# Hybrid decoder step: exact waits around the down projection, squares signalled per bank pair, a tail on three engines

**Profiler page.** The page is one execution under the profiler, slowest core; times in us unless marked ns, Lnnn a source line. Parts: engine busy times, 40 slices in busy tenths (PEclk is TensorE's granted clock), DMA queues, the critical chain, the costliest instruction groups (busy, mean ns, idle before and its releaser), DMA issues.

```text
span 3289.3 us, 56785 instructions
## 1 busy us (share of the span) xinstructions
PE 3105.5 (94%) x21865; PEld 2864.8 (87%) x21865; DVE 1104.5 (34%) x1862; ACT 1118.1 (34%) x2060; POOL 1121.8 (34%) x911
## 2 busy tenths in 40 slices
PE   8999998998797887998899999999999999999998
PEld 7999776767675555998899999999999999999997
DVE  3154100027333565013433232323333234444344
ACT  4222221225233366223533333333333333333333
POOL 2444333224000022334444434434434434343332
PEclk9999999968898899999999999999999999999999
DMA  6333223231544300432322222222222222222233
GB/s 186 83 82 81 76 74 109 56 88 39 102 118 135 55 1 15 158 129 89 101 80 83 83 81 82 83 81 81 83 83 80 83 76 80 80 83 77 77 122 114
DMA packets 385734, 285.25 MB, mean 87 GB/s; under 512 B 95549, under 2 KB 321949, under 8 KB 384270
## 3 DMA queue, kind: packets, MB, share of 16 engines
q1 hardware_dynamic: 382152, 275.50, 29.7%
q10 hardware_dynamic: 3472, 8.26, 0.7%
HBM read 259.98 MB, written 31.97 MB: 89 GB/s over the span
## 4 chain that ended last, share of the span: by engine, by line
PE 71%; issue 14%; POOL 5%; ACT 4%; DVE 4%; SPq 1%; POOLq 0%; DMA 0%; DVEq 0%; ACTq 0%
PE ps L2162 17%; PE ps L1634 11%; PE ps L1636 11%; PE ps L1635 11%; PE ps L2081 5%; POOL w_lo L1508 5%; PE ps L1615 1%; PE ps L2040 1%; ACT scores_p L906 1%; PE ps L1957 1%; PE ps L1694 1%; PE ps L2006 1%; PE ps L1695 1%; PE ps L1696 1%; SPq L524 1%
## 5 line engine op out<-in xcount | busy, mean ns | idle before, releaser
L1580 POOL TENSOR_TENSOR w_lo<-w_raw,w_hi 128x512 fp32r<-128x512 f32 x572 | 738.6, 1292 | 1156.0 <-ACT w_hi L998 656.6
L1634 PE MATMUL ps<-hT_hi,w_hi 128*128 128x288 f32 x3520 | 1047.2, 297 | 3.4 <-DVE ffn_xr L1435 2.8
L1635 PE MATMUL ps<-hT_lo,w_hi 128*128 128x288 f32 x3520 | 1040.2, 296 | 0.0
L1636 PE MATMUL ps<-hT_hi,w_lo 128*128 128x288 f32 x3520 | 1036.7, 295 | 0.0
L1634 PEld LDWEIGHTS ps<-hT_hi,w_hi 128*128 128x128 f32 x3520 | 661.3, 188 | 5.1 <-POOL w_lo L1580 3.0
L1636 PEld LDWEIGHTS ps<-hT_hi,w_lo 128*128 128x128 f32 x3520 | 664.4, 189 | 0.0
L1635 PEld LDWEIGHTS ps<-hT_lo,w_hi 128*128 128x128 f32 x3520 | 662.4, 188 | 0.0
L998 ACT ACTIVATE w_hi<-w_raw 128x512 fp32r<-128x512 f32 x336 | 213.6, 636 | 716.4 <-PE ps L1636 716.4
L1508 POOL TENSOR_TENSOR w_lo<-w_raw,w_hi 128x512 fp32r<-128x512 f32 x176 | 233.3, 1326 | 396.8 <-ACT w_hi L701 396.8
L701 ACT ACTIVATE w_hi<-w_raw 128x512 fp32r<-128x512 f32 x250 | 158.2, 634 | 617.1 <-PE ps L1636 215.3
L684 DVE TENSOR_TENSOR act_lo<-ffn_act_T,act_hi 128x576 fp32r<-128x576 f32 x172 | 220.2, 1281 | 328.6 <-ACT act_hi L677 328.6
(11 more groups left out here) (370 smaller groups left out, 3885.1 us busy)
## 6 DMA issues: line engine op xcount, KB each, us to landing
w_raw<-in_ffn_w_gate SPq DMA_DIRECT2D x172, 256.0 KB, 2.8
w_raw<-in_ffn_w_up SPq DMA_DIRECT2D x172, 256.0 KB, 2.8
w_raw<-in_ffn_w_down SPq DMA_DIRECT2D x172, 256.0 KB, 2.6
w_raw<-in_w_in SPq DMA_DIRECT2D x144, 256.0 KB, 2.7
w_raw<-in_w_out SPq DMA_DIRECT2D x64, 256.0 KB, 2.8
w_raw<-in_w_in SPq DMA_DIRECT2D x64, 128.0 KB, 2.7
cmp_rows<-in_cache_kv SPq DMA_DIRECT2D x64, 128.0 KB, 3.1
kv_rows<-in_cache_kv SPq DMA_DIRECT2D x32, 256.0 KB
```

What stands on the lines that cost most here:

```text
L1580: pool.tensor_tensor(w_lo[:, u % 2, :], w_raw[:, u % 4, :], w_hi[:, u % 2, :].bitcast(F32), ALU.subtract).then_inc(lo_done, 1)
L1634: pe.matmul(o, W[0], X[0], start=(k == 0), stop=False)
L1635: pe.matmul(o, W[0], X[1], start=False, stop=False)
L1636: i = pe.matmul(o, W[1], X[0], start=False, stop=(k == KT - 1))
```

**Timings so far.**

| what | before |
|---|---|
| time, median of 3 runs (lowest to highest) | 3278.22 us (3276.62 to 3296.93) |
| span of the profiled execution | 3289.3 us |
| TensorE matmul busy | 3105.5 us (94%) |
| DVE, ACT, POOL busy | 1104.5, 1118.1, 1121.8 us (34% each) |
| down projection: first matmul | 2688.10 us |
| last matmul of the down projection | ends 3254.1 us |
| table load for the square root in the tail | 1.28 us |
| last output row tile issued for storing | 3278.84 us |
| last store of the convolution rows issued | 3284.24 us |

**Task.**

```python
def block_tail(x, attn, ssm, ffn_hist, w_out, g_mix_post, g_ffn_pre, w_gate, w_up, dw_w, dw_b, w_down, g_ffn_post):
    mix = jnp.concatenate([attn, ssm], -1) @ w_out
    x = x + rmsnorm(mix, g_mix_post)
    h = rmsnorm(x, g_ffn_pre)
    gp = h @ w_gate
    full = jnp.concatenate([ffn_hist.astype(gp.dtype), gp], 1)
    act = jax.nn.gelu(causal_dwconv(full, dw_w, dw_b), approximate=True) * (h @ w_up)
    x = x + rmsnorm(act @ w_down, g_ffn_post)
    return x, full[:, -(FFN_CONV - 1):]
```

**Change tried.** The barriers ahead of and behind the down projection become waits on the very data: the last feed-forward tile runs outside its loop, with `down_lo` of unit 0 in its middle, and unit 0 of the down projection takes its bank pairs in the order 2, 3, 0, 1, where pairs 0 and 1 wait for the last reads of the feed-forward stage. The last four units of each chunk stand outside the loop; the last one signals each of its first three pairs by itself, and squares and copies wait for their own pair; the copies of a chunk are queued behind `down_lo` of the next chunk's unit 0, where they stood behind that of unit 1. In the tail the convolution rows come first: 43 plain matmuls with the identity replace the 43 transposes, four of them side by side in groups of 32 output partitions; they are copied out once and stored in eight pieces. The four matmuls that kept TensorE busy are gone. The square root's table is loaded earlier. Of each output tile VectorE takes 1536 columns; ScalarE scales the last 512, and GpSimd adds the residual to them. Some semaphores of earlier stages are merged (left out here).

```diff
@@ -603,14 +602,17 @@
                 sp.dma_start(x2r[0:n, t, :], x2d[t0:t0 + n, :]).then_inc(ld_x, 16)
                 for j in range(4):
                     down_load(3, j, 4 + t)
+            sp.wait_ge(fco_done, 1)
+            for j in range(4):
+                c0, c1 = 1408 * j, min(1408 * (j + 1), FF)
+                sp.dma_start(O["ffn_conv_prompt"].rearrange("l b k c -> (l b k) c")[:, c0:c1], fco[32 * j:32 * j + 2, 0:c1 - c0]).then_inc(y_stored, 16)
+                sp.dma_start(O["ffn_conv_sample"].rearrange("l b k c -> (l b k) c")[:, c0:c1], fco[32 * j + 2:32 * j + 18, 0:c1 - c0]).then_inc(y_stored, 16)
             for t, (t0, n) in enumerate(TILES):
                 sp.wait_ge(fin_y, t + 1)
+                sp.wait_ge(fin_p, t + 1)
                 dst = O["y_prompt"][0, t0:t0 + n, :] if t < 4 else O["y_sample"].rearrange("b t d -> (b t) d")
                 sp.dma_start(dst, x2r[0:n, t, :]).then_inc(y_stored, 16)
-            sp.wait_ge(fco_done, 3)
-            sp.dma_start(O["ffn_conv_prompt"].rearrange("l b k c -> (l b k) c"), fco[0:2, :]).then_inc(y_stored, 16)
-            sp.dma_start(O["ffn_conv_sample"].rearrange("l b k c -> (l b k) c"), fco[2:18, :]).then_inc(y_stored, 16)
-            sp.wait_ge(y_stored, 16 * (2 + NTT) + 128)
+            sp.wait_ge(y_stored, 16 * (8 + NTT) + 128)
             sp.wait_ge(ssd_stored, 48)
             sp.wait_ge(h0_stored[0], 64)
             sp.wait_ge(h0_stored[1], 64)
...
@@ -1003,39 +1005,47 @@
                 for j in range(2, 8):
                     hi_loop(j)
             gelu(FT)
-            join(act, 7)
-
-            def y_squares(c):
-
-                act.wait_ge(pe_unit, U_DOWN + FT * (c + 1))
-                for f in range(4):
-                    if c:
-                        act.wait_ge(sq_added, 31 + 4 * (c - 1) + f + 1)
-                    act.activation(sq4[:, f, :].rearrange("p (h x) -> p h x", h=2), ps[:, 2 * f:2 * f + 2, 0:HALF], ACT.Square).then_inc(sq_ready, 1)
-
+            act.sem_inc(phase, 1)
+
+            def y_square(c, f):
+
+                if f < 3:
+                    act.wait_ge(out_tile, 12 + 3 * c + f + 1)
+                else:
+                    act.wait_ge(pe_unit, U_DOWN + FT * (c + 1))
+                if c:
+                    act.wait_ge(sq_added, 31 + 4 * (c - 1) + f + 1)
+                act.activation(sq4[:, f, :].rearrange("p (h x) -> p h x", h=2), ps[:, 2 * f:2 * f + 2, 0:HALF], ACT.Square).then_inc(sq_ready, 1)
+
+            first, turns, last = loop_units()
             for c in range(4):
-                peeled, turns = loop_units(c)
-                for k in peeled:
+                for k in first:
+                    if k == 1 and c:
+                        for f in range(4):
+                            y_square(c - 1, f)
                     down_hi(act, c, k, None)
-                    if k == 1 and c:
-                        y_squares(c - 1)
+                if c == 0:
+                    act.wait_ge(f_ch, 4 * FT)
                 with act.Fori(0, turns) as i:
                     for j in range(4):
                         down_hi(act, c, 7 + j, i)
-            y_squares(3)
-            join(act, 8)
-
-            def fco_copy(b):
-
-                m = min(16, FT - 16 * b) * 128
-                act.wait_ge(fco_T, b + 1)
-                s = 4 * (1 - b % 2)
-                act.activation(fco[:, 2048 * b:2048 * b + m], ps[0:18, s:s + 4, :].rearrange("p b c -> p (b c)")[:, 0:m], ACT.Copy).then_inc(fco_done, 1)
-
-            act.wait_ge(inv_ready, 4)
+                for k in last:
+                    down_hi(act, c, k, None)
+            for f in range(4):
+                y_square(3, f)
+            act.activation(small[:, 36:37], small[:, 37:38], ACT.Sqrt)
+            act.sem_inc(phase, 1)
+
+            act.wait_ge(fco_T, 1)
+            act.activation(fco[0:114, :], ps[0:114, 0:3, :].rearrange("p b c -> p (b c)")[:, 0:1408], ACT.Copy).then_inc(fco_done, 1)
+            act.wait_ge(inv_ready, 5)
             act.activation(rs, rs, ACT.Sqrt).then_inc(rs_ready, 1)
-            for b in range(3):
-                fco_copy(b)
+            act.wait_ge(rs_ready, 5)
+            for t, (t0, n) in enumerate(TILES):
+                act.wait_ge(xT_ready, 2 * KT + 2 * NTT + t + 1)
+                if t >= 2:
+                    act.wait_ge(fin_p, t - 1)
+                act.activation(ytmp[0:n, t % 2, :], ps[0:n, 7 - 4 * (t % 2), :], ACT.Copy, scale=rs[0:n, t:t + 1]).then_inc(yt_ready, 1)
             join(act, 9)
 
 
...
@@ -1425,7 +1435,7 @@
             dve.wait_ge(x2_stored, 64 * NTT)
             dve.sem_inc(phase, 1)
 
-            with dve.Fori(0, FT) as f:
+            def ffn_tile(f, between):
                 P = lambda m: fwT[:, bass.ds(f, 1), m:m + 1].rearrange("p a c -> p (a c)")
                 x3 = xr2[:, 514:594].rearrange("p (s c) -> p s c", s=8)
                 dve.tensor_copy(x3[:, :, 0:2], fwT[:, bass.ds(f, 1), 0:16].rearrange("p a (s c) -> p (a s) c", s=8))
...
@@ -1443,6 +1453,8 @@
                 dve.scalar_tensor_tensor(xc2[:, 0:592], xr2[:, 1:593], P(17), xc2[:, 0:592], ALU.mult, ALU.add).then_inc(f_ch, 1)
                 dve.wait_ge(f_ch, f * 4 + 3)
                 dve.scalar_tensor_tensor(xc2[:, 0:592], xr2[:, 2:594], P(18), xc2[:, 0:592], ALU.mult, ALU.add).then_inc(g_sum, 1)
+                if between:
+                    between()
                 dve.wait_ge(pe_unit, f * 8 + (U_FFN + 8))
                 act_f = acT[:, bass.ds(f, 1), :].rearrange("p a c -> p (a c)")
                 dve.tensor_tensor(halves(act_f), ps[:, 2:4, 0:HALF], halves(rs2b[:]), ALU.mult).then_inc(up_done, 1)
...
@@ -1450,15 +1462,17 @@
                 dve.wait_ge(g_act, f + 1)
                 dve.tensor_tensor(act_f, act_f, gl[:], ALU.mult).then_inc(f_ch, 1)
                 dve.wait_ge(f_ch, f * 4 + 4)
-            join(dve, 7)
-
-            def y_out(c):
-
-                dve.wait_ge(pe_unit, U_DOWN + FT * (c + 1))
-                for f in range(4):
-                    dve.wait_ge(sq_ready, 32 + 4 * c + f + 1)
-                    dve.tensor_scalar(yT[:, 4 * c + f, :].rearrange("p (h x) -> p h x", h=2), ps[:, 2 * f:2 * f + 2, 0:HALF],
-                                      gains[:, 48 + 4 * c + f:49 + 4 * c + f], None, ALU.mult).then_inc(y_evac, 1)
+
+            with dve.Fori(0, FT - 1) as f:
+                ffn_tile(f, None)
+            ffn_tile(FT - 1, lambda: down_lo(dve, 0, 0, None))
+            dve.sem_inc(phase, 1)
+
+            def y_out(c, f):
+
+                dve.wait_ge(sq_ready, 32 + 4 * c + f + 1)
+                dve.tensor_scalar(yT[:, 4 * c + f, :].rearrange("p (h x) -> p h x", h=2), ps[:, 2 * f:2 * f + 2, 0:HALF],
+                                  gains[:, 48 + 4 * c + f:49 + 4 * c + f], None, ALU.mult).then_inc(y_evac, 1)
 
             def y_square_add(c, f):
 
...
@@ -1469,32 +1483,36 @@
                 else:
                     dve.tensor_copy(sqa[:], sq4[:, f, :]).then_inc(sq_added, 1)
 
+            first, turns, last = loop_units()
             for c in range(4):
-                peeled, turns = loop_units(c)
-                for k in peeled:
-                    down_lo(dve, c, k, None)
-                    if k == 1 and c:
-                        y_out(c - 1)
+                for k in first:
+                    if k or c:
+                        down_lo(dve, c, k, None)
+                    if k == 0 and c:
+                        for f in range(4):
+                            y_out(c - 1, f)
                     if k >= 3 and c:
                         y_square_add(c - 1, k - 3)
                 with dve.Fori(0, turns) as i:
                     for j in range(4):
                         down_lo(dve, c, 7 + j, i)
-            y_out(3)
+                for k in last:
+                    down_lo(dve, c, k, None)
             for f in range(4):
+                y_out(3, f)
                 y_square_add(3, f)
-            join(dve, 8)
+            dve.sem_inc(phase, 1)
 
             dve.wait_ge(sum3_ready, 3)
-            dve.tensor_scalar(rs[:, 0:4], ps[:, 7, 0:4], 1.0 / D, EPS, ALU.mult, ALU.add)
-            ch(dve.tensor_scalar(rs[0:64, 4:5], ps[0:64, 7, 4:5], 1.0 / D, EPS, ALU.mult, ALU.add))
+            dve.tensor_scalar(rs[:, 0:4], ps[:, 3, 0:4], 1.0 / D, EPS, ALU.mult, ALU.add)
+            ch(dve.tensor_scalar(rs[0:64, 4:5], ps[0:64, 3, 4:5], 1.0 / D, EPS, ALU.mult, ALU.add))
             dve.reciprocal(rs, rs).then_inc(inv_ready, 1)
-            dve.wait_ge(rs_ready, 4)
+            dve.wait_ge(rs_ready, 5)
             dve.wait_ge(ld_x, 64 + 16 * NTT)
             for t, (t0, n) in enumerate(TILES):
-                b = 4 * (t % 2)
+                b = 4 - 4 * (t % 2)
                 dve.wait_ge(xT_ready, 2 * KT + 2 * NTT + t + 1)
-                dve.scalar_tensor_tensor(x2r[0:n, t, :], ps[0:n, b:b + 4, :].rearrange("p b c -> p (b c)"), rs[0:n, t:t + 1], x2r[0:n, t, :],
```

(110 more changed lines are left out.)

**Forecast.** The prediction took the down projection to be bound by TensorE, idle only where a chunk or stage ends. Savings of 8.4 (chunk ends), 4.4 (stage start) and 6 us (tail) made 19 us, so 3259 us, range 3250 to 3271.

**After the run.**

| what | before | after |
|---|---|---|
| time, median of 7 runs each (lowest to highest) | 3282.75 us (3271.84 to 3296.93) | 3258.8 us (3249.1 to 3263.14) |
| span of the profiled execution | 3289.3 us | 3247.3 us |
| last start of the feed-forward stage's matmuls | 2682.9 us | 2670.3 us |
| from there to the first start of the down projection's | 5.2 us | 0.4 us |
| first to last start inside the down projection | 565.2 us | 552.4 us |

Starts are those of the high x high matmuls; the other two products of the same columns follow within some 0.5 us.

The account below looks back on a forecast made before the run.

Parts of the forecast that it names:

- waits of some 8 us at each chunk start: Down projection, strongest opposing case: new tail order and longer straight-line code expose these at three chunk starts, giving 3283 us.
- The stage's start: Start of the down projection: barrier costs 4.7 us; unit 0 prepared during the last tile saves 4.4 us.
- The chunk ends: Three chunk ends of the down projection: about 0.8 us of 3.6 us wait left each, 8.4 us saved.
- the signal per bank pair: Chunk ends: first three pairs are squared while the last are still being multiplied; part of the 8.4 us saved.
- The tail: From the last main matmul to the end, 35.2 us before: 6 us saved, between 4.6 and 10.
- the price of the convolution rows ahead of the first output tile: Tail: 43 matmuls at twice a transpose's 0.12 us cost 10 us; first tile starts about 3.7 us later.
- the table load: Tail: this load of 1.3 us moves off the chain.
- The tiles: Output tiles in the tail: a tile of 1536 columns should take 2.1 us instead of 2.3.
- GpSimd was expected to slow VectorE down: Output tiles: hardly faster beside GpSimd, as the same elementwise size took 1.35 us in the loop, 0.84 in the tail.
- Moving the convolution rows off the end: End of the tail: with overlapping squares and the table load off the chain, some 7 us saved.

**Why the predicted time was right, and the saving in it too small.**

The main cause of the result: TensorE hardly stands still around the down projection any more. (It runs in four chunks of 43 units of 24 matmuls; before, TensorE waited once at the stage's start and at three chunk ends.) These waits fell from 15.4 to 1.8 us, and with them went 7.4 us that the lower clock behind them had cost; 3.4 us came back, because one chunk had run at a quicker pace before. That leaves 17.6 us. The tail behind the last matmul shrank from 36.0 to 24.2 us; together 29.4 us in the traces, against a ratio of 0.992, or 26 us, in the timed runs. With the new tail alone, the four stalls were back (waits of 10.7 and 4.4 us) and the tail still took 24.2 us; with the new down projection alone, the tail took 36.0 us again and the stalls stayed away. So in the traces the two parts are independent and add up.

The prediction said 3259 us, and 3258.8 were measured. But its saving was 19 us from a median of three runs, 3278.22 us, and seven runs of the same kernel have a median of 3282.75. Its saving was below the interval of 20 to 33 us. That the time fits to 0.2 us is luck: the starting time was 4.5 us too low and the saving 5 us too small (19 against 24.0 between the medians), and the two cancelled. The waits of some 8 us at each chunk start that it feared did not come; they are 0.4 us.

- **The stage's start: 4.4 us forecast, 4.8 us found.** The reading was right: the wait at the barrier, 4.7 us, was all on TensorE's path. From the last feed-forward matmul to the first one of the down projection it is 0.4 us, where it was 5.2; a wait of 0.6 us stands ahead of the second unit. Putting the barrier and the late preparation of unit 0 back together brought 4.4 us of waiting back; the two were not taken apart.
- **The chunk ends: 8.4 us forecast, and the term was too small.** About 0.8 us of wait per chunk was expected to stay, in part at the second unit; 0.4 did, none of it there, and 9.5 us of waiting went. What the sum left out is the clock: behind stalls of 3.6 us and more TensorE was granted the lower level for some 3 to 5 us of its work (0.50 and 0.57 in two stretches of 4 us), worth 1.5 to 2.4 us each and 7.4 us over four stalls, the one at the start of the stage among them. The forecast priced the hole and not what follows it. With the new tail alone, one of four such stalls had no lower clock behind it and cost nothing more. From its first to its last matmul start the stage became 12.8 us shorter; it would have been some 3.4 us more, had the second chunk not run at 3.12 us per unit before.
- **Why the chunk ends shrank: half right.** The prediction named the signal per bank pair. With the squares waiting for the whole chunk again, the waits rose from 0.4 to 1.7 us each, not to 3.6. The larger part, 5.6 of 9.5 us, and the end of the lower clock at the chunk starts, come from queueing squares and copies ahead of the preparation of the next chunk's second unit: before, ScalarE and VectorE first did that preparation (1.35 us on VectorE) while TensorE waited for the copies behind it.
- **The tail: 6 us forecast, and again too small, with 11.8 us found.** The step that failed is the price of the convolution rows ahead of the first output tile. They were taken as 43 products of two transposes' time each, 10 us one after another. They take 2.59 us, because groups of 32 output partitions run side by side: with the same instructions ordered group by group they took 8.31 us and the tail 29.8 us. So the first tile started 3.8 us earlier than before, counted from the last main matmul, and not 3.7 us later. The other terms, 1.4 us behind the table load, 2.7 us in the tiles and 3.9 us at the end, are read from the two traces; no run took them apart.
- **The tiles: 2.1 us each forecast, 1.93 found** (3230.99 to 3238.71 us for four). GpSimd was expected to slow VectorE down, as preparation in the loop (1.35 us) was slower than an addition of the same size in the tail (0.84 us). The reading of those rows was right: an addition of two tensors in SBUF takes 0.75 us with GpSimd idle and 1.63 us beside it (last section). It did not carry over to the output tiles, where one operand comes from PSUM: VectorE took 1.81 us for 1536 columns beside GpSimd, 1.18 ns per column, where 2.34 us for 2048 columns were 1.14, hardly slower. Now the transposes set the tiles' pace, 7.90 us for four tiles, and VectorE waits 0.24 to 0.28 us for them.
- **Something given back at the end.** Moving the convolution rows off the end was put at some 7 us; 3.9 us came. Before, the last store was issued at 3284.24 us and the span ended 5.1 us later; now it is issued at 3240.80 us and the end comes 6.5 us later, with the DMA engines busy at a share of 0.82 to 0.87 from 3232 us on. The output tiles are now produced closer together than before, and their stores still run when the engines are done. That the stores would limit a still faster tail is read from the trace; no run tested it.

**What to carry to other kernels.**

Price a stall of the matmul engine as the hole plus what the granted clock shows in the rows behind it; here 1.5 to 2.4 us more behind seven of eight holes of 3.6 us and longer, nothing behind the eighth, and nothing behind holes of 1.7 us. When a consumer must release a buffer, look first at what stands ahead of it in its queue: the order brought more than the finer signal did. Before pricing small products by a row of their kind, check where their outputs lie: with 32 partitions apart and taken by turns, four go at the time of little more than one.

**What the runs showed of the hardware.**

**Executions differ before the change even begins.** Three kernels with the same code up to there (after the change, products group by group, squares for the whole chunk) started their last feed-forward matmul at 2670.3, 2691.7 and 2659.8 us, a spread of 32 us. Where it arises is seen in the granted clock of the attention and state-space stages, first with the products group by group (at 2691.7 us), then with the whole-chunk squares (2659.8 us):

```profile
600.00:700.00 100.00, 91.91 (x440) 0.87 0.21 53
...
1000.00:1100.00 100.00, 82.04 (x452) 0.82 0.54 122
1100.00:1200.00 100.00, 89.13 (x664) 0.86 0.08 16
```

```profile
600.00:700.00 100.00, 91.69 (x486) 0.95 0.26 64
...
1000.00:1100.00 100.00, 84.84 (x532) 0.88 0.54 116
1100.00:1200.00 100.00, 86.04 (x749) 0.97 0.01 1
```

TensorE is kept busy about alike there, but with gaps, and the slower execution was granted less clock. That the clock is the cause and not a companion was not tested. The difference of 42 us between the profiles before and after is therefore no measure of the change; the lengths of the changed stages are a better one.

**The same loop has two paces.** In the first chunk a unit took 3.12 us in three runs and 3.20 us in the other three, always at a granted clock of 1.00; from ScalarE's timeline with the new down projection alone, and then from the kernel after:

```profile
2741.84 0.63 ACT L673 ACTIVATE w_hi<-w_raw 128x512 fp32r<-128x512 f32 x1 [1.91 <-PE ps L2179]
...
2744.96 0.63 ACT L673 ACTIVATE w_hi<-w_raw 128x512 fp32r<-128x512 f32 x1 [1.91 <-PE ps L2179]
```

```profile
2742.09 0.63 ACT L677 ACTIVATE w_hi<-w_raw 128x512 fp32r<-128x512 f32 x1 [2.00 <-PE ps L2186]
...
2745.29 0.63 ACT L677 ACTIVATE w_hi<-w_raw 128x512 fp32r<-128x512 f32 x1 [2.00 <-PE ps L2186]
```

The kernel after and the one with squares for the whole chunk have the same code in this chunk and differ in its pace, 3.20 and 3.12 us. Over 43 units that is 3.4 us, which is the 3.3 us by which the stage is shorter with the new down projection alone (549.1 against 552.4 us). In the kernel before it was the second chunk: the first pair of lines is from its first chunk, the second from its second.

```profile
2818.36 0.64 ACT L675 ACTIVATE w_hi<-w_raw 128x512 fp32r<-128x512 f32 x1 [1.99 <-PE ps L2162]
2821.56 0.64 ACT L675 ACTIVATE w_hi<-w_raw 128x512 fp32r<-128x512 f32 x1 [1.99 <-PE ps L2162]
...
2836.52 0.63 ACT L675 ACTIVATE w_hi<-w_raw 128x512 fp32r<-128x512 f32 x1 [5.14 <-PE ps L2162]
2839.64 0.63 ACT L675 ACTIVATE w_hi<-w_raw 128x512 fp32r<-128x512 f32 x1 [1.91 <-PE ps L2162]
```

All other chunks of the six profiles ran at 3.20 us. Lengths of the stage are therefore compared with this in mind. Why the pace differs stays open.

**GpSimd beside VectorE costs one kind of operation and not another.** In the mixer's output projection, in the kernel before, the same addition of two SBUF tensors runs once with GpSimd idle and once beside it:

```profile
1372.35 0.75 DVE L1396 TENSOR_TENSOR mix_square_sums<-mix_square_sums,mix_squares 128x576 f32<-128x576 f32 x1
...
1373.48 1.28 POOL L1580 TENSOR_TENSOR w_lo<-w_raw,w_hi 128x512 fp32r<-128x512 f32 x1 [2.39 <-ACT w_hi L701]
1373.74 1.63 DVE L1396 TENSOR_TENSOR mix_square_sums<-mix_square_sums,mix_squares 128x576 f32<-128x576 f32 x1
```

It took 0.88 us longer with 1.0 us of GpSimd's work beside it. The output tiles' operation, with one operand in PSUM, took 1.18 ns per column beside 1.28 us of GpSimd's work, and 1.14 without. That the place of the operand decides it was not tested by itself.
